# Gate rows and routing-weight products moved behind the first experts of a two-layer diffusion trunk, with early splits of the first expert weights

## The chip, the cores and the metric

The kernel runs on one core of a Trainium2 chip. The metric is the device time of one execution in microseconds (us), the median of three runs. The engines named below are PE (matrix products), DVE (VectorE), ACT (ScalarE), POOL (GpSimd) and SP, which issues the DMAs. L with a number is a line of the kernel before.

## What is computed

Two layers of a transformer-like trunk, 256 tokens (128 of a prompt, 128 of a sample) of width 2048, all in fp32. Each layer has a mixer part (four token mixers, gates, an output projection) and a mixture of experts. Both are modulated by vectors m that come from the condition through a large matrix. The part that the change touches is the second half of a layer:

```
sh1, sc1, g1, sh2, sc2, g2 = modulation(cond, w_mod, b_mod)      # w_mod: 2048 x 12288 per layer
h2 = rmsnorm(x, norm2_g) * (1 + sc2) + sh2
pg = softmax(h2 @ w_rg + b_rg);  g_idx = argmax(pg)              # one of 4 groups
pe_top, e_idx = top_k(softmax(le[g_idx]), 2)                     # two of the group's 4 experts
combine = weights of the two experts, zero elsewhere             # 256 x 16
hid = silu(h2 @ w_eg[e]) * (h2 @ w_eu[e]) * combine[:, e]        # 16 experts, 256 hidden columns each
x = x + g2 * (hid @ w_ed)
```

## The kernel before

**Weights.** All weights stream from HBM in units of 1 MB (128 partitions x 4 blocks of 128 rows x 512 columns), through four slots `raw_w`. Each product is done as three fp32r products to keep fp32's digits: ACT copies a unit to `high_w` in fp32r (`split_high`, L554, two halves of a unit), DVE subtracts to get `low_w` (`split_low`, L880, two halves), and PE takes high x high, low x high and high x low. `high_w` and `low_w` have two slots each, so ACT and DVE can be at most two units ahead of PE. A slot of `raw_w` is free when its low halves are made, and SP then loads the unit four further on.

**Modulation.** The modulation vectors of the next layer are computed beside the work of this one, in pieces of 512 columns (a chunk, four units of `w_mod`, L1439). Their four slots `mod_w` lie in the same memory as `high_w` and `low_w`, so no expert weight can be split before the last modulation unit is used. At the end of a chunk DVE copies the sums (L887), PE turns them (L1447) and DVE adds them to `mod` (L893). Which chunks go beside which stage is told by `mod_stage`. In layer 0, two chunks go with the norm, two with the gate rows ("expert rows") and two with the sort; in layer 1 only the norm has two.

**Routing.** After the norm, PE makes the router's products (L1463). DVE finds group, rank and weights of each token, while PE turns the normed input back to token-major order in eight pieces (`turn_back`) and ACT copies these to `by_token` (L771). Then come the **gate rows**: g2 is needed as a row copied over all partitions, in eight pieces. POOL makes a diagonal matrix (`diag`, L1853), PE multiplies it by ones (L1490), ACT copies the sum to `gate_row` (L754). These are first read in the down products, after the experts. Then comes the **sort** in eight steps: PE multiplies `by_token` by the permutation `sort` (L1702), ACT copies the sum to `by_slot` and `win_high` (L791, L792), and DVE makes `win_low` (L1289). Two banks are used in turn, so a step waits for the subtraction of two steps before. Last come products that bring the routing weights into the sorted order (L1712, L1714) and turns of the permutation for the way back (L1457), whose results ACT copies to `unsort` and `unsort_rest` (L796, L797). Only then do the experts start.

**Experts.** Four groups of four experts. An expert chunk is one expert's gate and up weights, four units, 16 blocks of three products (L1768 to L1770). A chunk's activation goes from ACT (sigmoid, L721) over DVE (`hidden`, L1302 and L1306) to PE, which turns it before unit 3 of the next chunk (`hid_turn`, L1457), then to ACT (`hid_copy`, L805) and to DVE (`hid_rest`, L1312). The first group's chunks are written out and the other three groups run in a loop. At a group's start ACT and DVE also split the group's window of the sorted tokens (L814, L1324). In ACT's program a chunk is: split units 0 and 1, sigmoid of the chunk before, split units 2 and 3, `hid_copy` of the chunk before. No engine reorders this.

Of the kernel before, what the change touches and what calls it, by code (L numbers as in the profile page):

```python
# [155 lines left out]
def trunk(nc, io, places, sizes):  # L156
# [13 lines left out]
    def mod_stage(l, stage):  # L170
        spans = {"fourier": [(l, FIRST, FIRST + 2)], "attention": [(l, FIRST + 2, MODS - 2)]}
        if l + 1 < DEPTH:
            spans |= {"merge": [(l, MODS - 2, MODS)], "mixer rows": [(l + 1, 0, 2)], "norm": [(l + 1, 2, FIRST - 4)],
                      "expert rows": [(l + 1, FIRST - 4, FIRST - 2)], "sort": [(l + 1, FIRST - 2, FIRST)]}
        else:
            spans |= {"norm": [(l, MODS - 2, MODS)]}
        return [(m, c) for m, a, b in spans.get(stage, []) for c in range(a, b)]

    STAGES = ("fourier", "attention", "merge", "mixer rows", "norm", "expert rows", "sort")
# [10 lines left out]
    LAYER_CHUNKS = IN_CHUNKS + 1 + 2 * 4 * NCH + NCH + NE + DOWN  # L190
    LAM = [0.8 - 0.6 * math.exp(-0.3 * l) for l in range(DEPTH)]

    with ExitStack() as ctx:
# [64 lines left out]
        diag = place("diag", [P, 2, COLS], at=region + 8192)  # L258
# [8 lines left out]
        ones = place("ones", [P, P], at=ones_at)  # L267
# [58 lines left out]
        comb_taken = sem("comb_taken")  # L326

        back_turned, back_copied = sem("back_turned"), sem("back_copied")
        sort_summed, slots_high, slots_low = sem("sort_summed"), sem("slots_high"), sem("slots_low")
        windows_ready, window_high, window_low = sem("windows_ready"), sem("window_high"), sem("window_low")  # L330
# [52 lines left out]
        def _(sp):  # L383
# [47 lines left out]
            for l in range(DEPTH):  # L431
# [79 lines left out]
                def routing():  # L511
                    sp.dma_start(numbers[:, :], io["numbers"]).then_inc(numbers_in, 16)
                    load_mods(mod_stage(l, "norm") + mod_stage(l, "expert rows") + mod_stage(l, "sort"))
# [28 lines left out]
        def _(act):  # L542
            at = Cursor()

            def split_high(width=COLS):
# [5 lines left out]
                for h in range(HALVES):  # L551
                    need(act, unit_used, (u - SPLIT_SLOTS) * HALVES + h + 1)
                    ks = slice(h * HALF, (h + 1) * HALF)
                    act.activation(high_w[:, part, ks, 0:width], raw_w[:, slot, ks, 0:width], ACT.Copy).then_inc(high_ready, 1)  # L554

# [29 lines left out]
            for l in range(DEPTH):  # L585
# [194 lines left out]
                for i in range(2, 4):  # L780
                    copy_back(i)
                act.wait_ge(route_top, 2 * l + 2)
                act.activation(route[:, :, 43:44], route[:, :, 43:44], ACT.Exp).then_inc(route_exp, 1)
                for i in range(4, 2 * KB):
                    copy_back(i)
                gate_rows()

                for q in range(NK // 2):
                    act.wait_ge(sort_summed, NK // 2 * l + q + 1)
                    src = banks[2 + q % 2][:, :].rearrange("p (k n) -> p k n", k=2)  # L790
                    act.activation(by_slot[:, 2 * q:2 * q + 2, :], src, ACT.Copy)  # L791
                    act.activation(win_high[:, 2 * q:2 * q + 2, :], src[:, :, 0:P], ACT.Copy).then_inc(slots_high, 1)  # L792

                act.wait_ge(unsort_turned, l + 1)
                for h in range(2):
                    act.activation(unsort[:, 2 * h:2 * h + 2, :, :].rearrange("p g t n -> p (g t n)"), turn_banks[h][:, :], ACT.Copy).then_inc(unsort_ready, 1)  # L796
                act.activation(unsort_rest[:, :, :].rearrange("p t n -> p (t n)"), banks[4][:, 2 * P:(2 + TILES) * P], ACT.Copy).then_inc(unsort_ready, 1)  # L797

                mods_done.units += UPC * len(mod_stage(l, "norm") + mod_stage(l, "expert rows") + mod_stage(l, "sort"))
                mods_done()  # L800
# [15 lines left out]
                def experts(g):  # L816
                    first = None if at.first else act.value_load(spans[0:1, 0, bass.ds(g * PER, 1)], min_val=0, max_val=P)
                    for h in range(PER):
                        later = h or not at.first
                        for j in range(UPC):  # L820
                            if h == 0:
                                window_piece(j, first)
                            split_high()
                            if j == 1 and later:
# [4 lines left out]
                        else:  # L829
                            at.next("hid")  # L830
                        at.next("chunk")
                for name, n in (("hid", 1), ("window", UPC)):
# [37 lines left out]
        def _(dve):  # L870
            at = Cursor()

            def split_low(width=COLS):
# [3 lines left out]
                for h in range(HALVES):  # L877
# [3 lines left out]
                                      high_w[:, part, ks, 0:width].bitcast(F32), ALU.subtract).then_inc(low_ready[slot], 1)  # L881

# [90 lines left out]
            for l in range(DEPTH):  # L973
# [240 lines left out]
                done.then_inc(keys_ready, 1)  # L1214
                for t in range(TILES):
# [59 lines left out]
                mod_step(0)  # L1275
# [3 lines left out]
                done.then_inc(windows_ready, 1)  # L1279
                for _ in range(2 * KB):  # L1280
                    at.next("row")
# [619 lines left out]
```

## Time and profile before

| | |
|---|---|
| median of three runs | 2925.8 us (2925.13 to 2928.38) |
| time of the profiled execution | 2934.52 us |
| its span | 2932.6 us |
| PE busy | 2620.1 us, 89% of the span |
| DVE busy | 1571.4 us, 54% |
| ACT busy | 1275.3 us, 43% |
| mean granted clock of PE | 0.936 of full |

The span is the time from the first to the last instruction that the profile shows; 1.9 us of the profiled execution's time lie around it. A busy time counts how long instructions were under way and, for PE, not how well they were filled. Idle time of an engine has behind it what ended it, and that tells who waited for whom.

### The profile page before, as it was taken

Reading aid. Unit: us, or ns where it says so; the run is one execution under the profiler, and the core shown is the slowest. Engines: PE = TensorE matmul, PEld = TensorE weight load, DVE = VectorE, ACT = ScalarE, POOL = GpSimd, SP = SyncE. Lnnn points to the kernel's source line nnn. Section 1 sums busy time; section 2 is a strip of 40 time slices with the busy share of each in tenths; the row PEclk is TensorE's granted clock in tenths of the full one; section 3 lists DMA queues with packets and bytes.
Section 4 is the critical chain, followed back from the end, with each engine's and each line's share of the span. In section 5 each row is a group of like instructions: output and inputs, shape, how many; then the busy total and the mean of one; then the engine's idle time right before and its main releaser. Section 6 shows DMA issues by size and latency. Waiting matters only on the chain. (4 is left out here: it accounts for less than half of the span.)

```text
span 2932.6 us, 33895 instructions
## 1 busy us (share of the span) xinstructions
PE 2620.1 (89%) x12386; PEld 1946.5 (66%) x12387; DVE 1571.4 (54%) x2039; ACT 1275.3 (43%) x1720; POOL 38.7 (1%) x68
## 2 busy tenths in 40 slices
PE   6799778999999899888988987789999989798897
PEld 1488434888887475666766873468888868476675
DVE  0444323455454343688885443245454555378887
ACT  0244233434443232666764433334344433267675
POOL 0000000000000002000000000000000000200000
PEclk7799988999999898999988999899999999799998
DMA  9654886555555658678774559755555535368875
GB/s 392 250 194 165 335 322 270 186 189 185 185 190 188 270 203 315 230 290 313 291 273 149 195 211 359 295 227 185 191 185 177 199 110 194 132 231 310 310 295 219
DMA packets 115640, 690.00 MB, mean 235 GB/s; under 512 B 24748, under 2 KB 30668, under 8 KB 32944
## 3 DMA queue, kind: packets, MB, share of 16 engines
q1 hardware_dynamic: 115504, 688.08, 63.2%
q8 instruction: 98, 1.61, 0.2%
q14 instruction: 38, 0.31, 0.0%
HBM read 683.58 MB, written 4.46 MB: 235 GB/s over the span
## 5 line engine op out<-in xcount | busy, mean ns | idle before, releaser
L880 DVE TENSOR_TENSOR low_w<-raw_w,high_w 128x1024 fp32r<-128x1024 f32 (+1 forms) x912 | 1080.2, 1213 | 723.4 <-ACT high_w L554 718.3
L554 ACT ACTIVATE high_w<-raw_w 128x1024 fp32r<-128x1024 f32 (+1 forms) x912 | 938.9, 1051 | 734.6 <-PE bank L1421 669.0
L1419 PE MATMUL bank<-high_w,in_high 128*128 128x512 f32 (+1 forms) x1856 | 724.2, 390 | 20.4 <-DVE low_w L880 20.4
L1420 PE MATMUL bank<-low_w,in_high 128*128 128x512 f32 (+1 forms) x1856 | 720.3, 388 | 0.0
L1421 PE MATMUL bank<-high_w,in_low 128*128 128x512 f32 (+1 forms) x1856 | 720.2, 388 | 0.0
L1419 PEld LDWEIGHTS bank<-high_w,in_high 128*128 128x128 f32 x1856 | 351.7, 189 | 103.7 <-issue 33.8
L1421 PEld LDWEIGHTS bank<-high_w,in_low 128*128 128x128 f32 x1856 | 351.1, 189 | 70.9
L1420 PEld LDWEIGHTS bank<-low_w,in_high 128*128 128x128 f32 x1856 | 351.5, 189 | 69.9
L1439 PE MATMUL bank<-mod_w,cond 128*32 128x512 f32 x1536 | 241.9, 727 | 88.4 <-DMA mod_w<-in_w_mod 81.2
L1768 PE MATMUL bank<-high_w,win_high 128*128 128x512 f32 x512 | 212.0, 414 | 52.9 <-DVE low_w L880 50.2
L1769 PE MATMUL bank<-low_w,win_high 128*128 128x512 f32 x512 | 202.3, 395 | 0.0
L1770 PE MATMUL bank<-high_w,win_low 128*128 128x512 f32 x512 | 202.0, 395 | 0.0
L1439 PEld LDWEIGHTS bank<-mod_w,cond 128*32 128x32 f32 x1536 | 37.7, 119 | 204.3 <-DMA mod_w<-in_w_mod 117.6
L887 DVE COPY mod_sums<-bank 128x512 f32<-128x512 f32 x48 | 33.1, 690 | 241.5 <-PE bank L1439 241.5
L1768 PEld LDWEIGHTS bank<-high_w,win_high 128*128 128x128 f32 x512 | 97.5, 190 | 97.0 <-DVE low_w L880 49.5
L721 ACT ACTIVATE sig<-bank 128x256 f32<-128x256 f32 (+1 forms) x128 | 55.3, 485 | 172.5 <-PE bank L1421 168.4
L1770 PEld LDWEIGHTS bank<-high_w,win_low 128*128 128x128 f32 x512 | 97.3, 190 | 21.9
L1769 PEld LDWEIGHTS bank<-low_w,win_high 128*128 128x128 f32 x512 | 97.8, 191 | 17.6
L1807 PE MATMUL bank<-high_w,hid_high 128*128 128x512 f32 x256 | 102.7, 401 | 7.0 <-DVE low_w L880 7.0
L1808 PE MATMUL bank<-low_w,hid_high 128*128 128x512 f32 x256 | 101.6, 397 | 0.0
L1809 PE MATMUL bank<-high_w,hid_low 128*128 128x512 f32 x256 | 101.6, 397 | 0.0
L1420 PE MATMUL bank<-low_w,br_high 128*128 128x512 f32 x256 | 99.7, 389 | 0.0
(217 smaller groups left out, 2095.1 us busy)
## 6 DMA issues: line engine op xcount, KB each, us to landing
mod_w<-in_w_mod SPq DMA_DIRECT2D x192, 1024.0 KB, 7.9
raw_w<-in_w_gate SPq DMA_DIRECT2D x128, 1024.0 KB, 4.8
raw_w<-in_w_exp_gate_up SPq DMA_DIRECT2D x128, 1024.0 KB, 4.9
raw_w<-in_w_in SPq DMA_DIRECT2D x64, 1024.0 KB, 4.8
raw_w<-in_w_exp_down SPq DMA_DIRECT2D x64, 1024.0 KB, 5.3
raw_w<-in_w_branch SPq DMA_DIRECT2D x32, 1024.0 KB, 4.8
raw_w<-in_w_out SPq DMA_DIRECT2D x32, 1024.0 KB, 4.8
raw_w<-in_w_in_rest SPq DMA_DIRECT2D x8, 512.0 KB, 3.7
```

Source lines behind the costliest of these rows:

```text
L554: act.activation(high_w[:, part, ks, 0:width], raw_w[:, slot, ks, 0:width], ACT.Copy).then_inc(high_ready, 1)
L880: dve.tensor_tensor(low_w[:, part, ks, 0:width], raw_w[:, slot, ks, 0:width], high_w[:, part, ks, 0:width].bitcast(F32), ALU.subtract).the ...
L1419: pe.matmul(out, highs[:, kk, t, :], high_w[:, part, k, 0:width], start=start, stop=False)
L1420: pe.matmul(out, highs[:, kk, t, :], low_w[:, part, k, 0:width], start=False, stop=False)
L1421: done = pe.matmul(out, lows[:, kk, t, :], high_w[:, part, k, 0:width], start=False, stop=stop)
L1439: done = pe.matmul(mod_bank[32 * k:32 * k + 32, :], cond[:, j * KB + k, :], mod_w[:, slot, k, :], start=j == 0, stop=j == UPC - 1)
L1768: pe.matmul(out, win_high[:, kk, :], high, start=kk == 0, stop=False)
L1769: pe.matmul(out, win_high[:, kk, :], low, start=False, stop=False)
L1770: done = pe.matmul(out, win_low[:, kk, :], high, start=False, stop=kk == NK - 1)
L1807: pe.matmul(out, hid_high[:, kk, z, :], high_w[:, part, k, :], start=first, stop=False)
L1808: pe.matmul(out, hid_high[:, kk, z, :], low_w[:, part, k, :], start=False, stop=False)
L1809: done = pe.matmul(out, hid_low[:, kk, z, :], high_w[:, part, k, :], start=False, stop=last)
```

## The change

- The four modulation chunks that stood beside the gate rows and the sort of layer 0 now all stand between the turns back ("turn back"), two units after each piece; none is left beside the sort.
- The sort's eight steps come directly after. ACT writes `win_high` first and `by_slot` second, and DVE waits for the second.
- In the sort steps 3 to 6 ACT and DVE also split the first two expert units, one half in each step (`split_early`).
- The weights' products and the turns for the way back (`sort_outputs`) come behind the first expert chunk. ACT's copies of them come in the second chunk, after the split of its unit 2, and DVE's copy of the sorted weights after its unit 1.
- Each of the eight gate rows comes behind every second expert chunk: PE's product at the end of the chunk (`row_step`), ACT's copy at the end of ACT's part of the same chunk (`row_copy`). `diag` and `ones` lie elsewhere now, and POOL starts the diagonals when the router's products are done.

```diff
-                      "expert rows": [(l + 1, FIRST - 4, FIRST - 2)], "sort": [(l + 1, FIRST - 2, FIRST)]}
+                      "turn back": [(l + 1, FIRST - 4, FIRST)]}
...
-                for i in range(4, 2 * KB):
+                for i in range(2, 2 * KB):
                     copy_back(i)
-                gate_rows()
...
-                    act.activation(by_slot[:, 2 * q:2 * q + 2, :], src, ACT.Copy)
                     act.activation(win_high[:, 2 * q:2 * q + 2, :], src[:, :, 0:P], ACT.Copy).then_inc(slots_high, 1)
+                    act.activation(by_slot[:, 2 * q:2 * q + 2, :], src, ACT.Copy).then_inc(slots_kept, 1)
+                    if q == EARLY[0]:
+                        mods_done()
+                    if q in EARLY:
+                        split_early((q - EARLY[0]) % HALVES)
...
+                def row_copy(i):
+                    act.wait_ge(row_summed, at.next("row") + 1)
+                    act.activation(gate_row[:, :, :].rearrange("p t n -> p (t n)")[:, bass.ds(i * COLS, COLS)], mod_bank[:, :], ACT.Copy).then_inc(row_ready, 1)
...
                             split_high()
+                            if at.first and h == 1 and j == 2:
+                                unsort_copies()
...
                             hid_copy(g * PER + (h - 1))
                         else:
                             at.next("hid")
+                        if h % 2:
+                            row_copy(g * 2 + h // 2)
...
+                def row_step(half):
+                    n = at.next("row")
+                    pe.wait_ge(gate_diag_ready, at.next("diag") + 1)
+                    pe.wait_ge(row_ready, n)
+                    pe.matmul(mod_bank[:, :], ones[:, :], diag[:, half, :], start=True, stop=True).then_inc(row_summed, 1)
...
                         of_windows(count, lambda windows: expert_chunk(turned, piece, windows))
+                        if at.first and h == 0:
+                            sort_outputs()
+                        if h % 2:
+                            row_step(h // 2)
```

PE in layer 0 behind the router's products. `mod_w,cond` is a modulation unit, `const,mod_sums` the turn at a modulation chunk's end, `const,by_token_t` a piece turned back (four products each), `diag,ones` a gate row. Before:

```order
L1688 MATMUL bank<-ranks,ones 128x9 x2
L1457 MATMUL bank<-const,by_token_t 128x128 x24
L1490 MATMUL bank<-diag,ones 128x512
L1439 MATMUL bank<-mod_w,cond 32x512 x4
L1490 MATMUL bank<-diag,ones 128x512
L1439 MATMUL bank<-mod_w,cond 32x512 x4
L1490 MATMUL bank<-diag,ones 128x512
```

And with the change:

```order
L1733 MATMUL bank<-ranks,ones 128x9 x2
L1484 MATMUL bank<-mod_w,cond 32x512 x16
L1502 MATMUL bank<-const,by_token_t 128x128 x4
L1492 MATMUL bank<-const,mod_sums 128x2 x4
L1484 MATMUL bank<-mod_w,cond 32x512 x8
L1502 MATMUL bank<-const,by_token_t 128x128 x4
L1484 MATMUL bank<-mod_w,cond 32x512 x8
```

The gate rows are gone from here and the modulation units stand between the pieces turned back: four units first, then two behind each piece; the sort's 32 products follow in one piece.

ACT in expert chunks 1 to 3 of the written-out group. `high_w<-raw_w` is a half unit split, `sig` the sigmoid, `hid_high` the copy after `hid_turn`, `gate_row` the copy of a gate row. Before:

```order
L554 ACTIVATE high_w<-raw_w 128x1024 x4
L805 ACTIVATE hid_high<-bank 128x512
L554 ACTIVATE high_w<-raw_w 128x1024 x4
L721 ACTIVATE sig<-bank 128x256 x2
L554 ACTIVATE high_w<-raw_w 128x1024 x4
L805 ACTIVATE hid_high<-bank 128x512
```

And with the change:

```order
L555 ACTIVATE high_w<-raw_w 128x1024 x2
L821 ACTIVATE hid_high<-bank 128x512
L816 ACTIVATE gate_row<-bank 128x512
L555 ACTIVATE high_w<-raw_w 128x1024 x4
L734 ACTIVATE sig<-bank 128x256 x2
L555 ACTIVATE high_w<-raw_w 128x1024 x4
L821 ACTIVATE hid_high<-bank 128x512
```

A `gate_row` copy now stands between `hid_high` and the next chunk's half units, in every second chunk.

PE at the end of an odd chunk and the start of the next, before (`high_w,by_slot` is the part for a group's tokens beyond 128, jumped over where there are none):

```order
L1770 MATMUL bank<-high_w,win_low 128x512
L1773 MATMUL bank<-high_w,by_slot 128x512
L1774 MATMUL bank<-low_w,by_slot 128x512
L1737 UNCONDITIONAL_BRANCH
L1780 TENSOR_LOAD spans
```

And with the change:

```order
L1824 MATMUL bank<-high_w,win_low 128x512
L1827 MATMUL bank<-high_w,by_slot 128x512
L1828 MATMUL bank<-low_w,by_slot 128x512
L1789 UNCONDITIONAL_BRANCH
L1778 MATMUL bank<-diag,ones 128x512
L1834 TENSOR_LOAD spans
```

The row's product, which ACT's copy waits for, stands behind the last product of the chunk.

## Rows read from the trace of the kernel before

**Rows 1.** The page's busy times, with share of the span and count.
```profile
PE 2620.1 (89%) x12386; PEld 1946.5 (66%) x12387; DVE 1571.4 (54%) x2039; ACT 1275.3 (43%) x1720; POOL 38.7 (1%) x68
```

**Rows 2.** Timeline, layer 1: start us, us, engine, line, work, count [idle before <-releaser].
```profile
2544.38 0.60 ACT L771 ACTIVATE by_token<-bank 128x512 f32<-128x512 f32 x1 [0.26 <-PE bank L1457]
...
2563.74 13.98 PE L1702 MATMUL bank<-sort,by_token 128*128 128x256 f32 x64
2577.55 1.84 PE L1712 MATMUL bank<-comb,sort_windows 128*128 128x4 f32 x16
...
2580.61 0.38 PE L1457 MATMUL bank<-const,sort 128*128 128x128 f32 x2
2584.73 0.77 PE L1768 MATMUL bank<-high_w,win_high 128*128 128x512 f32 x1 [3.74 <-DVE low_w L880]
```

**Rows 3.** Stretches: from:to us, length, busy by engine (count), granted clock, DMA share, GB/s.
```profile
50.00:60.00 10.00, 8.20 (x40) 2.76 (x36) 0.86 (x2) 0.00 (x0) 0.00 (x0) 0.51 1.01 422
...
1130.00:1135.00 5.00, 5.00 (x24) 4.39 (x25) 3.38 (x26) 3.25 (x9) 0.00 (x0) 0.51 0.02 5
...
2540.00:2545.00 5.00, 4.34 (x20) 3.20 (x18) 4.13 (x25) 3.59 (x7) 1.07 (x2) 0.54 0.01 2
...
2585.00:2590.00 5.00, 5.00 (x14) 3.94 (x14) 4.17 (x4) 2.47 (x4) 0.00 (x0) 0.60 0.66 223
```

**Rows 4.** Timeline of layer 0, from the turns back to the first expert.
```profile
1131.24 4.28 PE L1457 MATMUL bank<-const,by_token_t 128*128 128x128 f32 x20
...
1138.12 1.13 PE L1490 MATMUL bank<-diag,ones 128*128 128x512 f32 x2
1139.28 0.60 ACT L754 ACTIVATE gate_row<-bank 128x512 f32<-128x512 f32 x1 [1.46 <-PE bank L1490]
...
1155.61 1.97 PE L1702 MATMUL bank<-sort,by_token 128*128 128x256 f32 x8
...
1192.70 0.77 PE L1768 MATMUL bank<-high_w,win_high 128*128 128x512 f32 x1 [3.74 <-DVE low_w L880]
```

**Rows 5.** The modulation weights' tile in 1093 to 1200 us.
```profile
DMA to landing us min/median/max: 4.6/6.8/10.9
```

**Rows 6.** Timeline of one expert chunk of the third group, all engines.
```profile
1313.03 0.60 PE L1457 MATMUL bank<-const,prod 128*128 128x128 f32 x4
1313.77 0.60 ACT L805 ACTIVATE hid_high<-bank 128x512 f32 x1 [4.08 <-PE bank L1457]
1314.26 3.89 ACT L554 ACTIVATE high_w<-raw_w 128x1024 fp32r<-128x1024 f32 x4
...
1315.35 4.63 DVE L880 TENSOR_TENSOR low_w<-raw_w,high_w 128x1024 fp32r<-128x1024 f32 x4
1316.63 0.50 PE L1768 MATMUL bank<-high_w,win_high 128*128 128x512 f32 x1 [0.23 <-DVE low_w L880]
...
1323.20 0.50 PE L1768 MATMUL bank<-high_w,win_high 128*128 128x512 f32 x1 [0.80 <-DVE low_w L880]
...
1326.10 0.60 PE L1457 MATMUL bank<-const,prod 128*128 128x128 f32 x4
```

**Rows 7.** Timeline at a group's end, before the fourth group.
```profile
1352.22 0.60 PE L1457 MATMUL bank<-const,prod 128*128 128x128 f32 x4
...
1356.99 0.50 PE L1768 MATMUL bank<-high_w,win_high 128*128 128x512 f32 x1 [1.42 <-DVE low_w L880]
```

**Rows 8.** PE after pauses of some 3 us; the windows rows are stretches as in Rows 3.
```profile
1261.54 0.79 PE L1768 MATMUL bank<-high_w,win_high 128*128 128x512 f32 x1 [2.70 <-issue]
...
1262.00:1264.00 2.00, 2.00 (x6) 1.52 (x6) 1.60 (x4) 0.00 (x0) 0.00 (x0) 0.50 0.84 332
...
1523.81 0.58 PE L1819 MATMUL bank<-sorted_high,unsort 128*128 128x512 f32 x1 [2.67 <-DVE sorted_low L1358]
...
1524.00:1526.00 2.00, 1.67 (x4) 0.75 (x3) 0.29 (x1) 0.00 (x0) 0.00 (x0) 0.52 0.04 8
...
2412.88 0.47 PE L1419 MATMUL bank<-high_w,in_high 128*128 128x512 f32 x1 [3.05 <-DVE low_w L880]
```

## Prediction before the run

> **What bounds the kernel now.** I read the busy times first [rows 1]: PE is busy 89% of the span, DVE 54%, ACT 43%. The change adds and removes almost no work on any engine, so busy shares can't price it; the order of waits must. The stretches in question are two, once in each layer: the front, from the turns back to the first expert product, and the expert chunks.
>
> In the front of layer 1 the last copy of `by_token` starts at 2544.38 and takes 0.60, but the sort starts at 2563.74 [rows 2]. The 18.8 us between are the eight gate rows, and nothing else hides there. The sort takes 13.98, the weights' products and turns run from 2577.55 to 2580.99, and then PE waits 3.74 for the first split weights. In layer 0 the same stretch runs from 1131.24 to 1192.70, with the sort from 1155.61 [rows 4], and the modulation's loads share it: in 1130 to 1135 the DMA stands still (share 0.02), because all four slots are full and PE is busy with other things [rows 3].
>
> In an expert chunk I follow ACT [rows 6]. PE's turn at 1313.03 (before unit 3) lets ACT copy at 1313.77. At 1314.26, 1.23 after the turn, ACT starts to split the next chunk's unit 0, while PE still works on unit 3. DVE's low half follows at 1315.35, and PE resumes at 1316.63 after only 0.23 of idle time. So PE's old chunk ended at 1316.40, 3.37 after the turn. The chain ACT, DVE, PE is just in time: whatever delays ACT's split by over 0.2 us stops PE.
>
> **The change: the front, a gain.** *Layer 1.* Without gate rows the sort can start at about 2545.0 (2544.38 + 0.60). PE's clock is then low (0.54 in 2540 to 2545), as it was when the experts started before (0.60 in 2585 to 2590, so some 4 us at half speed) [rows 3]. Under dense work I let 4 us at half speed pass, a loss of 2.0 in the sort instead of at the experts' start, where the same 2.0 is won. The early splits put a half unit (3.89/4 = 0.97 on ACT, 4.63/4 = 1.16 on DVE [rows 6]) into four steps. A step has 13.98/8 = 1.75 of PE; two copies and a half unit make about 1.9 on ACT, so I add 0.9 in all. The sort is 16.9. From its last product ACT's two copies and DVE's subtraction take an estimated 1.7; the 3.74 wait for split weights is gone since they are ready. The experts start at 2545.0 + 16.9 + 1.7 = 2563.6 instead of 2584.73: 21.1 won. Against it, the 3.4 of products and turns now stand between chunks 0 and 1, where ACT and DVE can be only two units ahead and PE is the bound: 3.4 paid, less about 0.8 of a stall in chunk 1 that they cover. With the clock's 2.0, layer 1 wins 20.5. Bounds: 16 (low clock through half the sort) and 23 (no low clock).
>
> *Layer 0.* PE takes four waiting units from 1131.2 at 1 to 2 us each; the first frees its slot at about 1133. The smallest time to landing is 4.6 [rows 5], and at start-up, where the DMA is the bound, it moves 422 GB/s with a share of 1.01, so 1 MB (1.049 million bytes) in 2.48 [rows 3]. Twelve units remain: 1133.2 + 4.6 + 11 x 2.48 = 1165.1. The last unit's products, DVE's copy of the sums and the turn take about 3.2, so the sort starts at 1168.3, later than before, but free of modulation. The clock in such a DMA-bound stretch changes between its levels (0.51 in 50 to 60 [rows 3]); I take 1.5 for it, a sort of 16.4 and 1.7 behind it: the experts start at 1186.4 instead of 1192.70. That wins 6.3, less 3.4, plus 2.0 and 0.8: 5.7. Bounds 0 (slower DMA, low clock) and 9. The fronts together win 26 (16 to 32).
>
> **The change: gate rows in the experts, a loss.** PE's part is small: one product of about 1 us. The point is ACT's copy. It stands in ACT's program behind the copy after the turn and ahead of the next chunk's splits, and it waits for a product that PE issues only when the chunk is over. Queued behind it on ACT are the splits of the next two units; DVE waits for these, and PE for DVE. Counted from the turn: the chunk ends at 3.37 [rows 6]; a gate row takes 1.16 from PE's start to ACT's copy (1138.12 to 1139.28 [rows 4]); from that copy to the next instruction is 0.49, as from 1313.77 to 1314.26 [rows 6]. The split starts at 5.02 instead of 1.23: 3.8 later, 3.7 with a little overlap at PE's end. Everything behind keeps its distances: DVE is late by as much, so the 0.80 stall at unit 2 [rows 6] remains. PE idles 3.0 instead of 0.23 and has 1.0 more work.
>
> At a group's end the chain is longer by the window's piece, but the same: turn at 1352.22, PE again at 1356.99 after 1.42 idle [rows 7], so the chunk ended at 3.35 and the copy delays what follows by 3.7 again. Of the eight rows of a layer seven are followed by expert chunks: 7 x 3.7 = 25.9. Behind the eighth stands a sigmoid that only waits for the chunk's end and is late by 1.16 + 0.49 less 0.2: 1.4. A layer loses 27.3, two lose 54.6 (bounds 50 and 58).
>
> The fourteen new pauses of 3.0 also touch the clock. After a pause of 2.70 (1261.54) the granted clock was 0.50 in 1262 to 1264; after one of 2.67 (1523.81) it was 0.52 in 1524 to 1526, 1.2 instead of 2.4 GHz; after one of 3.05 (2412.88) the first product took 0.47 against 0.79 and 0.58 in the two slow cases, so the clock had stayed up [rows 8]. So about ten of fourteen may start slow. Half speed for 3 to 4 us costs 1.5 to 1.9, of which the 0.8 stall takes a part: I take 0.7 each, 7 in all (0 to 18). The Trainium skill (TensorE: Matmul & The Clock Gate, section "HAM oscillation — how this bites in real kernels") describes kernels that pay for the lowered clock again in each round because of a wait in each round; by that every pause would pay, about 10 instead of 7, and the two slow pauses out of three lean its way.
>
> POOL's diagonals start later, but it has some 26 us for each pair of chunks. The swap of ACT's two sort copies and the earlier `mod_store` cost nothing: DVE waited for both before. `unsort`'s copies fall where ACT idled 4.08 for the turn [rows 6].
>
> **Sum.** -26.2 + 54.6 + 7 = +35.4. On the profiled execution: 2934.5 + 35.4 = 2969.9. The median of the runs before lies 8.7 lower, so I predict 2925.8 + 35.4 = 2961.
>
> **Rivals.** *A, the copies hide.* Only PE's own product would cost: 14 x (1.0 - 0.2) = 11, and with 26 won the kernel would take 2925.8 - 15 = 2911. It decides as soon as ACT's split doesn't stand on PE's path. ACT's 43% speaks for it [rows 1]; the 0.23 of slack speaks against it [rows 6], and so does the place of the copy in ACT's order. The Trainium skill (Perfetto Trace Analysis, section "Identifying the Most-Contended Engine") takes occupancy as the measure for ScalarE and the most-contended engine as the one to relieve; by that rule work on ACT is free and A would be the result. Chance 0.05.
>
> *B, the delay is partly made good.* If each pause were followed by a chunk without its 0.80 stall and without a lower clock, a step would cost 2.9: 14 x 2.9 + 2.8 = 43, less 26: +17, 2943. It needs DVE to be ahead after the pause, and it is exactly as late as ACT. Chance 0.08.
>
> *C, the front gives little.* If layer 0 wins nothing (the DMA ends later, the sort runs at half speed) and layer 1 16, and every pause costs 1.5 of clock: +54.6 - 16 + 21 = +60, 2985. Chance 0.06.
>
> *D, no net effect*: gain and loss each off by some 20 in opposite directions, within 0.2% of 2925.8. Chance 0.01.
>
> **How the numbers follow.** My forecast has 0.80. Its own bounds are 50 - 32 = +18 and, short of all ends meeting, +56: 2944 to 2982; with part of B the range 2943 to 2982 holds over 8 in 10. Faster by over 0.2% (about what a measurement of this kernel tells from no change) is A alone: 0.05. Within 0.2%: 0.02, D and the edge of B. Slower: 0.93.
>
> **What would show it.** Right: the timeline of ACT in every second expert chunk has `gate_row` with over 3 us idle ahead of it, ended by PE; PE idles about 3.0 in front of the next chunk's first product, released by `low_w`; turn-to-turn times of some 16.8 in place of 13.07 in every second chunk; the first expert product 21 us earlier in layer 1 and 4 to 8 in layer 0. Wrong: ACT idle ahead of `gate_row` below 1 us, PE's first product directly behind the row's, or a sort that starts before 1160 or after 1175.

## The result, and the profile after

The change made the kernel slower, by what was forecast.

| | before | after |
|---|---|---|
| median | 2927.1 us (2925.13 to 2930.73, 4 runs) | 2964.9 us (2961.81 to 2967.46, 4 runs) |
| ratio, 95% interval | | 1.0128 (1.0114 to 1.0142) |
| span of the profiled execution | 2932.6 | 2962.7 |
| mean granted clock of PE | 0.936 | 0.931 |

The page's busy times have hardly moved against [rows 1]; PE shows 14 us more for the same number of products:

```profile
PE 2634.1 (89%) x12386; PEld 1962.8 (66%) x12387; DVE 1573.1 (53%) x2039; ACT 1277.4 (43%) x1720; POOL 50.3 (2%) x68
```

**The expert chunks.** This is the timeline of all engines at an odd chunk's end in layer 0; [rows 6] showed the end of the chunk ahead of this one, before the change, and the distances from the turn are the same at both (start us, us, engine, line, work, count [idle before <-releaser]):

```profile
1334.43 0.60 PE L1502 MATMUL bank<-const,prod 128*128 128x128 f32 x4
...
1335.16 0.60 ACT L821 ACTIVATE hid_high<-bank 128x512 f32 x1 [3.31 <-PE bank L1502]
...
1337.39 0.39 PE L1824 MATMUL bank<-high_w,win_low 128*128 128x512 f32 x1
...
1337.62 1.02 PE L1778 MATMUL bank<-diag,ones 128*128 128x512 f32 x2
...
1338.78 0.60 ACT L816 ACTIVATE gate_row<-bank 128x512 f32 x1 [3.03 <-PE bank L1778]
1339.28 3.89 ACT L555 ACTIVATE high_w<-raw_w 128x1024 fp32r<-128x1024 f32 x4
1340.36 4.72 DVE L907 TENSOR_TENSOR low_w<-raw_w,high_w 128x1024 fp32r<-128x1024 f32 x4 [3.75 <-ACT high_w L555]
...
1341.64 0.79 PE L1822 MATMUL bank<-high_w,win_high 128*128 128x512 f32 x1 [3.00 <-DVE low_w L907]
```

Read it from the turn at 1334.43. ACT is through with `hid_high` at 1335.76 and could split at once, as it did before, but the next instruction in its program is the row's copy. It stands idle for 3.03, until PE's product of the row is made, and that comes only after the chunk's last product. Then ACT splits (4.85 after the turn, where it was 1.23), DVE makes the low half, and PE, which had nothing to do in the meantime, resumes after 3.00 of idle time (0.23 before). Over all sixteen copies the tile's view has the idle time of ACT ahead of them:

```profile
  PE bank L1778: 48.3, 16
```

That is 3.0 a row. And the clock: the stretch behind the pause (columns as in [rows 3]) has PE at 0.59 of full, near the lower of its two levels (1.2 of 2.4 GHz), while the stretch that leads into it had it at 1.00:

```profile
1336.00:1341.00 5.00, 2.64 (x10) 1.50 (x8) 1.25 (x2) 2.22 (x3) 2.26 (x4) 1.00 0.72 290
1341.00:1344.00 3.00, 2.36 (x6) 1.88 (x7) 3.00 (x4) 2.71 (x5) 2.11 (x1) 0.59 0.19 25
```

**The fronts.** The timeline of layer 1, which answers to [rows 2], and then that of layer 0, which answers to [rows 4]:

```profile
2565.33 14.37 PE L1751 MATMUL bank<-sort,by_token 128*128 128x256 f32 x64 [0.73 <-issue]
...
2582.32 0.47 PE L1822 MATMUL bank<-high_w,win_high 128*128 128x512 f32 x1 [2.63 <-DVE win_low L1326]
```

```profile
1165.32 17.11 PE L1751 MATMUL bank<-sort,by_token 128*128 128x256 f32 x64
...
1185.10 0.77 PE L1822 MATMUL bank<-high_w,win_high 128*128 128x512 f32 x1 [2.66 <-DVE win_low L1326]
```

In both, PE's last wait is now for the sort's own last subtraction (`win_low`) and no longer for split weights. Everything ahead of these places shifts between two profiles for reasons outside the change, so I measure stages, each from its own first product. The keys are PE's products of ranks and numbers, which start the routing in a layer; the last turn ends its expert chunks.

| us, layer 0 / layer 1 | before | after |
|---|---|---|
| keys to sort | 26.5 / 26.6 | 41.2 / 8.0 |
| sort to first expert product | 37.1 / 21.0 | 19.8 / 17.0 |
| first expert product to last turn | 220.0 / 217.1 | 249.1 / 248.9 |

The fronts win 2.6 and 22.6, the expert stages lose 29.1 and 31.8: together +35.7, and the medians differ by 37.8. The two profiled executions differ by only 30.1, since the one after the change reached layer 0's keys 4.9 earlier (1124.2 instead of 1129.1), a part that the change does not touch.

One thing in the table is not the kernels' own. Before the change, layer 0's expert stage holds a pause of PE of 2.70 at 1261.54 that no wait explains ([rows 8]; the releaser is "issue"), and with it a chunk of 15.8 from turn to turn where its neighbours have 13.0. No other profile has one there but that of the kernel without rows, below, in layer 1. Without it layer 0 would have lost 31.8 too.

### The profile page after: what moved, and what is told of

It reads as the page before. It is cut to its first block and busy times, and to the rows that moved or that the text cites. A ratio compares the mean times of both kernels' runs of the same rounds, so it can differ in the third digit from the quotient of the medians.

```text
span 2962.7 us, 33931 instructions
## 1 busy us (share of the span) xinstructions
PE 2634.1 (89%) x12386; PEld 1962.8 (66%) x12387; DVE 1573.1 (53%) x2039; ACT 1277.4 (43%) x1720; POOL 50.3 (2%) x68
## 5 line engine op out<-in xcount | busy, mean ns | idle before, releaser
L907 DVE TENSOR_TENSOR low_w<-raw_w,high_w 128x1024 fp32r<-128x1024 f32 x904 | 1072.2, 1213 | 758.3 <-ACT high_w L555 753.1
L555 ACT ACTIVATE high_w<-raw_w 128x1024 fp32r<-128x1024 f32 x904 | 932.8, 1051 | 760.5 <-PE bank L1466 670.5
L1822 PE MATMUL bank<-high_w,win_high 128*128 128x512 f32 x512 | 219.6, 429 | 72.1 <-DVE low_w L907 66.8
L1823 PE MATMUL bank<-low_w,win_high 128*128 128x512 f32 x512 | 210.7, 411 | 0.0
L1824 PE MATMUL bank<-high_w,win_low 128*128 128x512 f32 x512 | 210.0, 410 | 0.0
L1484 PEld LDWEIGHTS bank<-mod_w,cond 128*32 128x32 f32 x1536 | 38.4, 120 | 209.1 <-DMA mod_w<-in_w_mod 127.5
L1464 PE MATMUL bank<-high_w,br_high 128*128 128x512 f32 x256 | 99.6, 389 | 0.0
```

The costliest lines, as they stand in the source:

```text
L907: dve.tensor_tensor(low_w[:, part, ks, 0:width], raw_w[:, slot, ks, 0:width], high_w[:, part, ks, 0:width].bitcast(F32), ALU.subtract).the ...
L1464: pe.matmul(out, highs[:, kk, t, :], high_w[:, part, k, 0:width], start=start, stop=False)
L1484: done = pe.matmul(mod_bank[32 * k:32 * k + 32, :], cond[:, j * KB + k, :], mod_w[:, slot, k, :], start=j == 0, stop=j == UPC - 1)
L1822: pe.matmul(out, win_high[:, kk, :], high, start=kk == 0, stop=False)
L1823: pe.matmul(out, win_high[:, kk, :], low, start=False, stop=False)
L1824: done = pe.matmul(out, win_low[:, kk, :], high, start=False, stop=kk == NK - 1)
```

## The experiments

The theory to be tested is that of the prediction: the loss is a matter of order, since a row's copy stands in ACT's program in front of splits that PE needs just in time, while it waits for a product at the chunk's end. The rival is that a row simply costs what it does (PE's product, ACT's copy, or the pauses' clock), wherever the copy stands. The kernels were run in two sessions, in which the kernel before took 2934.8 (13 runs) and 2931.9 us (10 runs). Since it varies by 22 and 29 us within a session, I compare ratios to it, and above all the stages above. A total "by the ratio" is the ratio times the 2927.1 of the first runs.

**The copy later.** ACT's copy of a row goes behind the sigmoid of the following chunk, behind two units of splits; PE's product stays where it is.

```diff
                             if j == 1 and later:
                                 sigmoids(...)
+                            if j == 1 and h % 2 == 0 and later:
+                                row_copy(g * 2 + (h // 2 - 1))
...
-                        if h % 2:
-                            row_copy(g * 2 + h // 2)
```

> The changed kernel with one move: ACT's copy of a gate row stands behind the sigmoid of the next chunk, after the splits of its units 0 and 1, and no longer ahead of these splits. PE's products stay where they are. Theory (ACT's wait ahead of the splits is the loss): each of the 14 pauses of PE shrinks by 3.0 us, the clock stays up (5 to 8 us), and two ends of a layer win about 1 each, so 2965 - 42 - 8 = about 2914 us (2908 to 2922), below the kernel before. Rival (the rows cost by PE's product and by what it breaks up): the pauses stay and the time is 2950 or more.

Measured: 2903.7 us (2901.6 to 2905.84), ratio 0.989 (0.9868 to 0.9911). It is faster than both kernels, and faster than I expected (2914, 2908 to 2922; by the ratio it is 2895). The expert stages take 218.7 and 219.7, 30.4 and 29.2 less than after the change; I had expected 51 in all, mainly because I let PE's products of the rows, 1.0 each, go on costing time. ACT's timeline in a chunk behind a row:

```profile
1366.83 0.60 ACT L821 ACTIVATE hid_high<-bank 128x512 f32 x1 [3.37 <-PE bank L1504]
1367.33 3.89 ACT L555 ACTIVATE high_w<-raw_w 128x1024 fp32r<-128x1024 f32 x4
1371.12 0.65 ACT L734 ACTIVATE sig<-bank 128x256 f32<-128x256 f32 x2
1371.64 0.61 ACT L816 ACTIVATE gate_row<-bank 128x512 f32 x1
1372.12 2.06 ACT L555 ACTIVATE high_w<-raw_w 128x1024 fp32r<-128x1024 f32 x2
```

The same copy now has no idle time ahead of it. The four split halves run directly behind `hid_high`, and the row's sum has long been in its bank when ACT comes to it. The same work in another place costs next to nothing; the theory holds and the rival falls.

**The rows moved, nothing else.** The kernel before with the gate rows behind every second chunk as in the change; modulation, sort steps, splits and outputs are as before.

```diff
-                gate_rows()
...
                             at.next("hid")
+                        if h % 2:
+                            row_copy(g * 2 + h // 2)
```

> The kernel before with one part of the change alone: the gate rows go behind every second expert chunk, with ACT's copy as in the change; modulation, sort, splits and the weights' products stay as before. Theory: the front of layer 1 loses its 18.8 us of rows, that of layer 0 some 8 (modulation no longer shares PE with rows), and the experts pay 61: 2927 - 27 + 61 = about 2961 us (2954 to 2968), so nearly the whole loss of the change is here. Rival (the early splits or the products moved behind chunk 0 cost as much as the rows): 2945 or less.

Measured: 2967.8 us (2962.95 to 2968.53), ratio 1.0109 (1.0088 to 1.013), by which it is 2959, as expected. Expert stages 247.7 and 246.2. From the keys to the first expert it takes 61.9 and 29.0 (before 63.6 and 47.6). So this one part makes the whole loss (57 us in the expert stages against 20 won in the fronts), and it makes 18.6 of the 22.6 won in layer 1's front.

**No rows in the experts.** The kernel after without the gate rows of the second half: it leaves out PE's products and ACT's copies, so its output is not the program's; POOL still makes the diagonals.

```diff
-                        if h % 2:
-                            row_copy(g * 2 + h // 2)
...
-                        if h % 2:
-                            row_step(h // 2)
```

> The changed kernel with the gate rows of the second half left out (no product on PE, no copy on ACT; the down products read the rows of the first half instead, POOL still makes the diagonals). Theory: all that rows cost in the experts goes, 54.6 of delays and 7 of clock: about 2903 us (2898 to 2910); this is also 24 below the kernel before, which is what the front has won. Rival (front won little, rows cost little more than that): 2920 or more.

Measured: 2914.1 us (2910.21 to 2917.18), ratio 0.9925 (0.9902 to 0.9949). By the ratio this is 2905, as expected. The expert stages are 219.2 and 220.5, so the rows cost 29.9 and 28.4 in the kernel after, 58.3 together. But layer 1's stage has the odd pause here, at the same place as layer 0's before the change:

```profile
2627.82 0.49 PE L1820 MATMUL bank<-high_w,win_high 128*128 128x512 f32 x1 [2.84 <-issue]
```

That chunk takes 16.1 from turn to turn where its neighbours have 13.0. With this taken off, the stages are 219.2 and 217.4, and the rows cost 29.9 and 31.5, 61.3 together. Against that the later copy (218.7 and 219.7) pays 1.8 for fourteen rows, 0.1 each. PE's product is hidden too: at a group's end PE waits 0.5 to 0.6 where it waited 1.42 without one [rows 7], so the product fills idle time.

With it the clock's part can be seen. These are the groups of PE's work in layer 0's expert stage, after the change and without rows (busy us, mean ns of one | idle before):

```profile
L1822 PE MATMUL bank<-high_w,win_high 128*128 128x512 f32 x256 | 109.8, 429 | 36.3 <-DVE low_w L907 33.6 <-DVE win_low L1326 2.7
L1823 PE MATMUL bank<-low_w,win_high 128*128 128x512 f32 x256 | 105.3, 411 | 0.0
```

```profile
L1820 PE MATMUL bank<-high_w,win_high 128*128 128x512 f32 x256 | 105.5, 412 | 23.9 <-DVE low_w L905 21.3 <-DVE win_low L1323 2.6
L1821 PE MATMUL bank<-low_w,win_high 128*128 128x512 f32 x256 | 100.7, 393 | 0.0
```

A product is listed with 0.39 at full clock and 0.63 at the lower one, and the next starts 0.23 or 0.43 later. In the stage after the change 62 of the 768 are of the long kind (65 in layer 1). Without rows it is 6 (7 in layer 1, all behind the odd pause). Thirteen of the fourteen pauses were followed by 6 to 14 such products, eight of them at once and five within 1.5 us: 119 in all at 0.2 each, 24 us of slower work. The sum of PE's idle time rose only by 12.4 and 10.5 (36.3 and 35.8 against 23.9 and 25.3), not by fourteen times 2.8: much of the slower work ran into stalls that PE would have had anyway.

What the clock cost in time is seen from turn to turn. In a group's middle, behind the one pause without slow products (1404.36), a chunk takes 16.7 instead of 13.1: 2.77 is more pause and 0.86 the row's product, and nothing is left over. With 7 or 8 slow products it takes 17.1, 0.4 more. With 14 (the pause at 2799.66) it takes 18.4, 1.7 more, and the first row of each layer is like that (13 and 14 slow products, 18.3 and 18.4 instead of 12.8, some 1.9 for the clock). At a group's end it is 3.6 more (19.1 instead of some 15.5), and nothing is left for the clock, or 0.4 in the one case with 14. Added up, the clock cost some 8 us, of which three pauses made 5.6.

**The product early.** PE's product of a row goes ahead of the chunk's unit 3, directly behind the turn; ACT's copy stands where the change put it.

```diff
                             hid_turn(turned_bank, 1)
+                            if row is not None:
+                                row_step(row)
...
-                        if h % 2:
-                            row_step(h // 2)
```

> The changed kernel with the other move: ACT's copy stays where it is, but PE makes the row's product before unit 3, right behind the turn that ACT waits for anyway. Theory: ACT finds the sum ready some 0.1 us after its copy of the turn and splits 0.8 us later than without a row, while PE works 1.0 more: about 0.8 a row, 14 of them 11 us, so some 2913 us (2907 to 2921), the same as with the copy moved. Rival (a copy on ACT ahead of the splits is itself too dear, wait or no wait): 2930 or more here, while the later copy is fast.

Measured: 2929.4 us (2918.7 to 2935.25, 10 runs), ratio 0.9977 (0.9959 to 0.9996). Expert stages 226.6 and 229.6: 7.4 and 9.1 above the kernel without rows (12.2 in layer 1 without its odd pause), 1.0 to 1.2 for each of sixteen rows, where I had 0.8. All engines at a group's end:

```profile
1352.57 0.60 PE L1502 MATMUL bank<-const,prod 128*128 128x128 f32 x4
1353.00 1.02 PE L1778 MATMUL bank<-diag,ones 128*128 128x512 f32 x2
1353.31 0.60 ACT L821 ACTIVATE hid_high<-bank 128x512 f32 x1 [3.35 <-PE bank L1502]
1354.06 0.69 DVE L1352 TENSOR_TENSOR hid_low<-bank,hid_high 128x512 f32 x1 [1.00 <-ACT hid_high L821]
1354.17 0.60 ACT L816 ACTIVATE gate_row<-bank 128x512 f32 x1 [0.26 <-PE bank L1778]
...
1355.84 1.99 ACT L555 ACTIVATE high_w<-raw_w 128x1024 fp32r<-128x1024 f32 x2
...
1358.19 0.50 PE L1824 MATMUL bank<-high_w,win_high 128*128 128x512 f32 x1 [1.41 <-DVE low_w L907]
```

Here the copy is in the same place as in the change, but waits for 0.26 instead of 3.03, and PE's pause is 1.41, as before the change [rows 7]. So it is the wait, not the copy's presence, that made some 70% of the loss (58.3 less 16.5, or 61.3 less 19.6). What remains is PE's product, which in this place fills no idle time: most chunks with a row are 0.9 to 1.0 longer. The expected total was missed (2913, 2907 to 2921, against 2929), but by the ratio it is 2920, 0.25% off, and the stages miss by 0.2 to 0.4 a row. Four of the six chunks between one group and the next had 6 or 7 of PE's products at 0.63, the lower clock, and were 1.3 to 1.6 longer still; that is most of the difference.

**Twice the pauses.** The kernel after with fourteen more of them: behind each even chunk but a layer's first, PE makes one more product of the same size and ACT copies it out ahead of the next splits.

```diff
...
+                        else:
+                            pe.wait_ge(row_ready, at.done("row"))
+                            pe.matmul(mod_bank[:, :], ones[:, :], const[:, 0:512], start=True, stop=True).then_inc(more_summed, 1)
...
+                        else:
+                            act.wait_ge(more_summed, at.next("more") + 1)
+                            act.activation(mod_sums[:, :], mod_bank[:, :], ACT.Copy).then_inc(more_ready, 1)
```

> The changed kernel with 14 more of the same pauses: behind every even chunk but the first of a layer PE makes one more 128x512 product (of constants) into the same bank and ACT copies it to scratch ahead of its next splits. Theory (each row's copy delays the whole chain by 3.8 us): these chunks get longer by the 3.8 that the odd ones have (13.1 to 16.9 us from turn to turn in the middle of a group, 12.8 to 16.7 in the first), in all 14 x 3.9 = 55 us: about 3020 us (3012 to 3028), and the expert stage 249 + 27 = 276 us in each layer. Rival (part of the loss of a pause is made good by the chunk behind it): under 3005, and stages under 268.

Measured: 3033.7 us (3021.38 to 3035.84), ratio 1.033 (1.0294 to 1.0366). By the ratio it is 3024, within the 3012 to 3028 that I expected. Expert stages 277.6 and 278.2: 28.5 and 29.3 more for seven pauses each, 4.1 a pause. All engines at one of the added ones:

```profile
1341.09 0.60 PE L1508 MATMUL bank<-const,prod 128*128 128x128 f32 x4
...
1345.35 0.60 ACT L860 ACTIVATE mod_sums<-bank 128x512 f32<-128x512 f32 x1 [2.93 <-PE bank L1857]
1345.85 3.89 ACT L556 ACTIVATE high_w<-raw_w 128x1024 fp32r<-128x1024 f32 x4
...
1348.21 0.79 PE L1828 MATMUL bank<-high_w,win_high 128*128 128x512 f32 x1 [2.89 <-DVE low_w L913]
```

The price is linear: the pauses don't help each other, and DVE does not get ahead in between (PE idles 2.9 to 3.0 in front of most of them). Rival B needed that it does.

**Rows alone, copy later.** The second kernel with the copy's place of the first.

> The kernel before with the rows moved and ACT's copy behind the next chunk's sigmoid; modulation, sort, splits and weights' products as before. Theory: the expert stage falls from 248 and 246 us to about 220 and 217, some 57 us below the run with rows alone: 2911 us (2904 to 2918), clearly below the kernel before. Beside the run with all of the change and the later copy it shows what the other parts are worth: by the fronts 5 us, of which the products behind chunk 0 give 3 back. Rival (the other parts carry the gain): 2925 or more.

Measured: 2906.9 us (2899.57 to 2915.56), ratio 0.9905 (0.987 to 0.9939); keys to first expert 62.0 and 29.1, expert stages 218.9 and 217.8. So the rows, well placed, bring about 28 us alone by the ratio, and 20 by the stages. The full change with the later copy is at 61.7 and 24.9, 218.7 and 219.7: the other parts (modulation out of the sort, early splits, moved outputs) win 4.1 in the front of layer 1 and 0.3 in that of layer 0, and layer 1's expert stage gives back 1.9. The totals (2903.7 and 2906.9) differ by 3 us with intervals that overlap.

**Without the early splits.** The first kernel with the splits of the first two units behind the sort, not in it.

```diff
-                    if q in EARLY:
-                        split_early((q - EARLY[0]) % HALVES)
```

> The kernel with the copy moved behind the sigmoid, without the early splits: the first units are split after the sort, as before the change. Theory: after the sort's last copies ACT needs one half unit (1.0) and DVE one (1.2) more, so PE waits about 3.4 instead of 2.66, while the sort itself is 0.5 shorter; with some lowered clock at the experts' start 1 to 2 us a layer longer from sort to experts' start and a little behind it: 2 to 4 us above the copy moved alone. Rival (the early splits are what shortens the front): 6 us or more above it.

Measured: 2906.6 us (2903.19 to 2912.26), ratio 0.9916 (0.9887 to 0.9945), by the total not to be told from the first. From the sort to the experts it takes 19.5 and 17.3 (with splits 18.9 and 17.0), 0.3 to 0.6 more. In layer 1:

```profile
2547.10 0.76 PE L1810 MATMUL bank<-high_w,win_high 128*128 128x512 f32 x1 [3.26 <-DVE low_w L900]
```

PE waits 3.26 for split weights here against 2.63 for the sort's own chain. Behind that wait the experts of layer 1 take 222.9 instead of 219.7, nearly all of it ahead of the first turn, with a granted clock of 0.66 in 2547.1 to 2556 where the first kernel had 0.83 in the 8.4 us from its own first product. Layer 0 shows nothing of the kind (218.7 in both). So the stages say 0.6 and 3.5, 4 us in all, the upper end of the expected 2 to 4. Some 3 of it is a longer spell at the lower clock in one layer of two; another profile may not have it.

**Earlier early splits.** The first kernel with the splits in the sort's steps 1 to 4, on the idea that the splits in the later steps stand in the way of the sort's last copies and subtractions.

```diff
-EARLY = range(3, 3 + SPLIT_SLOTS * HALVES)
+EARLY = range(1, 1 + SPLIT_SLOTS * HALVES)
```

> The kernel with the copy moved behind the sigmoid, and the early splits in sort steps 1 to 4 in place of 3 to 6. In the changed kernel DVE's last early subtraction stands ahead of its last sort subtraction, so PE waits 2.66 us ahead of the first expert product where I had taken 1.7. Theory: that wait falls to about 1.7, so sort to experts 16.0 in place of 17.0 us in layer 1, and the whole is 2 us shorter than with the copy moved alone. Rival (the wait is that of the two copies and the subtraction): it stays at 2.6.

Measured: 2904.3 us (2898.4 to 2919.72), ratio 0.9914 (0.9882 to 0.9946). Sort to experts is 19.4 and 17.0, no better than with the later splits (18.9 and 17.0). The wait fell, but only to 2.31, and the sort took the difference (14.68 against 14.36 in layer 1):

```profile
2553.63 0.47 PE L1824 MATMUL bank<-high_w,win_high 128*128 128x512 f32 x1 [2.31 <-DVE win_low L1328]
```

This idea fell: a third of the hoped 1.0 came, and the sort gave it back. What stands between PE's last sort product and its first expert product, with early splits in either place, is ACT's two copies, DVE's subtraction, and some 0.9 more. In the kernel after, the subtraction starts at 2580.99 (0.4 late, behind a low half) and takes 0.42, but PE's product starts at 2582.32. The code has PE read the number of windows there; whether that is the 0.9 was not measured.

## Why the prediction was right

The sum was made of the fronts, the moved outputs and the rows, and the stages give each of them (us; the rows below the first two are for both layers):

| term | predicted | measured |
|---|---|---|
| first expert earlier, layer 1 | -21.1 | -22.6 |
| first expert earlier, layer 0 | -6.3 | -2.6 |
| moved outputs and clock at the experts' start | +1.2 | +2.6 (without rows, against before) |
| rows in the experts, with their clock | +61.6 | +58.3 |
| sum | +35.4 | +35.7 |

With the odd pause taken off both stages that have one, the rows cost 61.3, the moved outputs 2.3, and the sum is +38.4, beside the 37.8 of the medians.

**The row's delay was the step that carried the sum, and it held.** 3.7 a row was read from [rows 4], [rows 6] and [rows 7] as turn to chunk's end (3.37), row (1.16), copy (0.49), less 1.23. In the profile after, ACT's split starts 4.85 behind the turn instead of 1.23, 3.6 later, and PE's pause is 3.00 as forecast. From turn to turn it is 16.7 where the clock stayed up, and mostly 17.1, where I had 16.8. The undoing of the wait alone (the later copy, the early product) takes the loss away, and doubling it doubles it.

**The clock term was right in its net size for a partly wrong reason.** I had about ten of fourteen pauses followed by the lower level and 0.7 for each, 7 in all. It was thirteen of fourteen and 1.7 of slower work for each, 24 in all, but the stalls that follow took most of it, and some 8 are left. They are not spread as I had them: ten of the thirteen paid 0 to 0.5, and three paid 1.7 to 2.0. So the near agreement of 7 and 8 is in part luck. The Trainium skill (TensorE: Matmul & The Clock Gate, section "HAM oscillation — how this bites in real kernels") tells of a kernel that paid for the lower clock in every round. Its waits were about 3 to 5 us. Of the pauses here eight were 2.98 to 3.00 and six 3.83 to 4.20, so the prediction stretched that case when it had all fourteen pay by it. Thirteen saw the clock fall, which is nearer to that than my ten; the 10 us that I had worked out for it were not quite paid.

**Layer 1's front was better than read by 1.5.** The term for the low clock at the sort's start was wrong: I let 2.0 pass there, but the clock was up:

```profile
2565.00:2570.00 5.00, 4.67 (x22) 4.11 (x23) 1.03 (x5) 1.97 (x5) 0.00 (x0) 1.00 0.01 2
```

The sort took 14.37 instead of 16.9. The 0.9 for early splits within it was 0.4 (14.37 against 13.98 [rows 2]). The estimate of 1.7 behind it was 2.63, so that the vanished wait of 3.74 gave 1.1 and not 2.0.

**Layer 0's front was worse by 3.7,** and its 2.6 lie outside the 4 to 8 that were named as a sign. Of the steps there the DMA's 2.48 a unit was right; PE takes units 2.5 apart where it waits for them:

```profile
1146.19 1.07 PE L1484 MATMUL bank<-mod_w,cond 128*32 128x512 f32 x8 [0.72 <-DMA mod_w<-in_w_mod]
...
1148.69 1.07 PE L1484 MATMUL bank<-mod_w,cond 128*32 128x512 f32 x8 [0.84 <-DMA mod_w<-in_w_mod]
...
1151.17 1.06 PE L1484 MATMUL bank<-mod_w,cond 128*32 128x512 f32 x8 [1.42 <-DMA mod_w<-in_w_mod]
```

But the start was late: keys to sort was 41.2 and not 39.2, and 1.8 of that had come by the last unit's products (1161.92, 37.8 behind the keys, where the loads had been reckoned to end 36.0 behind them). The sort took 17.11 and not 16.4, since it began at half clock, behind a stretch in which PE waited for the DMA; the 1.00 of layer 1 above is 0.50 here:

```profile
1165.00:1170.00 5.00, 5.00 (x14) 4.10 (x14) 0.16 (x1) 0.87 (x2) 0.00 (x0) 0.50 0.00 0
```

And the same 2.66 instead of 1.7 stood behind it. The rows alone, without any of this, gave 1.7 in that front, so the rearranged modulation won about 1 us there.

**The rivals.** A (the copies hide, 2911) was not the kernel's result, but it is what the copy's later place gives: its condition, that ACT's split doesn't stand on PE's path, was the right one to name, and it went further than A's 15 of gain: the ratio of 0.989 is 32 us, the stages say 23 (20 without the odd pause of the kernel before). The 11 that A had for PE's product were not paid, since it hides as well. So the rule of the Trainium skill (Perfetto Trace Analysis, section "Identifying the Most-Contended Engine") that goes by occupancy was right about the copy's work, 0.6 on an engine busy 43%, and silent on what decided, the 3.03 of waiting in front of it. B had 2.9 for a pause; the added ones cost 4.1 each. C had the fronts at 16 and the clock at 21; the fronts gave 25.2, and the clock's 21 was close to the gross 24 but not to the 8 that were paid. D would have needed two misses of 20, and the largest miss was 3.7.

**A limit of these numbers.** Stages that no kernel here touches differ between profiles: from the start to layer 0's keys it was 1117.7 to 1133.3 us, and from layer 0's last turn to layer 1's keys 1115.8 to 1127.6. This is as large as several of the effects above. In the profiles it accounts for the kernel without rows (span 2911.0) coming out slower than the one with well-placed rows (2901.5): 8.7 of the 9.5 lie ahead of layer 0's keys, and the stages give 1.7. Nothing here shows where it comes from.

## What to carry to other kernels

Where an engine feeds another just in time, price an added instruction by what it waits for and by what is queued behind it, not by its duration or by the engine's busy share: a copy of 0.6 us on an engine that is busy 43%, with the product that it waits for, cost 3.6 each time, 4.2 with the clock, and 0.1 when the copy stood two units further on. When work is to be moved into such a loop, keep a product and the copy that waits for it apart, and look where each falls. Moving the copy back was enough here and turned +1.3% into -1.1%, with the product left where PE had idle time; moving the product forward instead cost 1.0 to 1.2 a row, since PE had none there. And judge such a change by its stages, since parts that it doesn't touch can vary by more than it brings.

## What the runs showed of the hardware

- A pause of 2.98 to 4.20 us of PE in dense work was followed by the lower clock in 13 of 14 cases, for 6 to 14 products that started 0.43 apart instead of 0.23. In five cases the first products still ran at full clock and the level fell within 1.5 us, as here in the timeline of PE after the change:

```profile
1279.17 0.50 PE L1822 MATMUL bank<-high_w,win_high 128*128 128x512 f32 x1 [3.00 <-DVE low_w L907]
1279.51 0.40 PE L1823 MATMUL bank<-low_w,win_high 128*128 128x512 f32 x1
...
1280.30 0.63 PE L1823 MATMUL bank<-low_w,win_high 128*128 128x512 f32 x1
1280.72 0.63 PE L1824 MATMUL bank<-high_w,win_low 128*128 128x512 f32 x1
```

- Where the first product alone is looked at, as I did for [rows 8], such a case passes for one without a drop. In the third case of [rows 8] there was none: the products behind 2412.88 go on at 0.39 to 2418.
- What the lower clock behind a pause cost in time hung on how much of the slower work met a later stall (0.80, or 1.94 where a group begins): with 6 to 8 slow products it was 0 to 0.5 us, with 13 or 14 it was 1.7 to 2.0 in three cases and 0.4 in a fourth.
- Two of the twenty expert stages had a pause of PE of 2.70 and 2.84 that no wait in the profile explains, both where the written-out group ends and the loop begins, and both were followed by the lower clock.
